# At two layer norms, low parts move from GpSimd to VectorE, and the in-place shift of the stream moves behind them

### What is the reference?

```python
def layer_norm(x, g, b):
    xf = x.astype(jnp.float32)
    mu = jnp.mean(xf, axis=-1, keepdims=True)
    xc = xf - mu
    var = jnp.mean(xc * xc, axis=-1, keepdims=True)
    y = xc * lax.rsqrt(var + LN_EPS) * g.astype(jnp.float32) + b.astype(jnp.float32)
    return y.astype(x.dtype)
...
    h = layer_norm(x, ln0_g, ln0_b)
    for l in range(DEPTH_2):
        proj = h @ w_in[l] + b_in[l]
...
        h = layer_norm(DEEPNORM_ALPHA * h + attn_out, ln1_g[l], ln1_b[l])
        u = jnp.square(jax.nn.relu(h @ w_ff1[l] + b_ff1[l]))
        ffn_out = u @ w_ff2[l] + b_ff2[l]
        h = layer_norm(DEEPNORM_ALPHA * h + ffn_out, ln2_g[l], ln2_b[l])
```

### Which lines change?

VectorE computes each low part as (normalised value + bias) - high part, two tiles behind its norms. GpSimd no longer takes part. ScalarE adds the bias to `h` in place only after all high parts of both halves, ahead of its splits of the next weight panels. The function `dve_ln` of the second norm calls `norm_split` in the same way. Beside this, several semaphores of GpSimd's loads are merged (they are not shown).

```diff
--- before.py
+++ after.py
@@ -705,13 +706,16 @@
             act.wait_ge(sem("normed"), 16 * m + 8 * s + k + 1)
             nc.scalar.activation(xa[:, k, 0, half(s)], h[:, k, half(s)], ACT.Identity, bias=col(b, k))\
                 .then_inc(sem("ln_hi"), 1)
-            act.wait_ge(sem("ln_hi"), 16 * m + 8 * s + k + 1)
+
+        def act_ln_h(act, m, s, k, b):
+            act.wait_ge(sem("ln_lo"), 16 * m + 8 * s + k + 1)
             nc.scalar.activation(h[:, k, half(s)], h[:, k, half(s)], ACT.Identity, bias=col(b, k)).then_inc(sem("ln_h"), 1)
 
-        def pool_ln_lo(pool, m, s, k):
-            pool.wait_ge(sem("ln_h"), 16 * m + 8 * s + k + 1)
-            nc.gpsimd.tensor_tensor(xa[:, k, 1, half(s)], h[:, k, half(s)], xa[:, k, 0, half(s)].bitcast(F32),
-                                    ALU.subtract).then_inc(sem("ln_lo"), 1)
+        def dve_ln_lo(dve, m, s, k, b):
+            dve.wait_ge(sem("ln_hi"), 16 * m + 8 * s + k + 1)
+            nc.vector.scalar_tensor_tensor(out=xa[:, k, 1, half(s)], in0=h[:, k, half(s)], scalar=col(b, k),
+                                           in1=xa[:, k, 0, half(s)].bitcast(F32), op0=ALU.add, op1=ALU.subtract)\
+                .then_inc(sem("ln_lo"), 1)
...
@@ -771,6 +775,8 @@
                 panel(first, j)
+                if s == "ffn2" and j == 0:
+                    act.wait_ge(sem("ln_h"), 32)
                 if s == "ffn2" and j < KC:
                     nc.scalar.activation(acc[:, j], h[:, j], ACT.Identity, scale=ALPHA, bias=col("b_ff2", j))\
...
@@ -1200,19 +1206,15 @@
-            for k in range(KC):
-                pool_ln_lo(pool, 0, 0, k)
-            for k in range(KC):
-                pool_ln_lo(pool, 0, 1, k)
...
@@ -1983,6 +1981,9 @@
             for k in range(KC):
                 act_ln_out(act, 0, 1, k, "ln0_b")
+            for s in range(2):
+                for k in range(KC):
+                    act_ln_h(act, 0, s, k, "ln0_b")
             for q in (4, 5, 6):
                 split_to("mix2_in", q)
...
@@ -2058,6 +2059,9 @@
             for k in range(KC):
                 act_ln_out(act, 1, 1, k, "ln1_b")
+            for s in range(2):
+                for k in range(KC):
+                    act_ln_h(act, 1, s, k, "ln1_b")
             for q in (4, 5, 6):
                 split_to("ffn2", q)
...
@@ -2469,6 +2473,15 @@
+            def norm_split(m, s, g, b, beside=lambda k: None):
+                for k in range(KC):
+                    dve_norm(dve, m, s, k, g)
+                    if k >= 2:
+                        dve_ln_lo(dve, m, s, k - 2, b)
+                    beside(k)
+                for k in (KC - 2, KC - 1):
+                    dve_ln_lo(dve, m, s, k, b)
+
@@ -2487,8 +2500,7 @@
             split_to("mix2_in", 0)
             dve_var_rs(dve, chain, 0, 0)
-            for k in range(KC):
-                dve_norm(dve, 0, 0, k, "ln0_g")
+            norm_split(0, 0, "ln0_g", "ln0_b")
             dve_post_rs(dve, chain, 3, 1)
             post3(1, 0)
             post3(1, 1)
@@ -2499,8 +2511,7 @@
             dve_var_rs(dve, chain, 0, 1)
-            for k in range(KC):
-                dve_norm(dve, 0, 1, k, "ln0_g")
+            norm_split(0, 1, "ln0_g", "ln0_b")
             for q in (4, 5, 6):
                 split_to("mix2_in", q)
```

More of the change, by code:

```diff
@@ L177 @@
 BLOCK_AT = [3, 3, 4, 5, 5, 6, 7, 7] + [8 + b for b in range(24)]
+POOL_IN = (2, 2, 2, 1)
 NA_END = [next(i for i in range(NA_PAIRS) if KC * c + KC - 1 in blocks_beside(i, 6, NA_PAIRS)) for c in range(6)]
@@ L1128, in _ @@
             pool.wait_ge(sem("pre_lo"), KC)
[L1129 to L1132, removed]
+            pool.dma_start(g_wg[:, :], gate_w).then_inc(sem("tables_in"), 16)
+            pool.dma_start(masks_in[:, :, :], mask).then_inc(sem("tables_in"), 16)
+            pool.dma_start(c_w2[:, :, :], cmp_w2).then_inc(sem("tables_in"), 16)
+            pool.dma_start(c_pos[:, :, :], cmp_pos).then_inc(sem("tables_in"), 16)
             pool.wait_ge(sem("cmp_zero"), 1)
@@ L1144, in load_w1 @@
                 pool.dma_start(c_w1[:, q % 2], cmp_w1[q // 2][:, CMP_STEP * (q % 2):CMP_STEP * (q % 2 + 1)])\
-                    .then_inc(sem(f"cmp_w1_in{q % 2}"), 16)
+                    .then_inc(sem(f"pool_in{q % 2}"), 16)
             pool.wait_ge(sem("v_turn"), 6)
@@ L1172, in _ @@
             pool.wait_ge(sem("h_ready"), 4 * KC)
-            pool.dma_start(wst[:, :, :], w_s).then_inc(sem("wst_in"), 16)
-            pool.dma_start(bs[:, :, :], b_s).then_inc(sem("sgu_in"), 16)
-            pool.wait_ge(sem("wst_in"), 16)
+            pool.dma_start(wst[:, :, :], w_s).then_inc(sem("pool_in2"), 16)
+            pool.dma_start(bs[:, :, :], b_s).then_inc(sem("pool_in3"), 16)
+            pool.wait_ge(sem("pool_in2"), 16)
             pool.affine_select(out=wst[:, :, :], in_=wst[:, :, :], compare_op=ALU.is_ge, fill=0.0, base=0,
@@ L1202, in _ @@
             pool.wait_ge(panel_done, BASE["ffn1"] + 64)
-            pool.dma_start(ropes[:, :, :], rope).then_inc(sem("rope_in"), 16)
+            pool.dma_start(ropes[:, :, :], rope).then_inc(sem("pool_in2"), 16)
             def load_rpb(hd):
-                pool.dma_start(t2[:, hd % 4], rpb[hd]).then_inc(sem(f"rpb_in{hd % 4}"), 16)
+                pool.dma_start(t2[:, hd % 4], rpb[hd]).then_inc(sem(f"pool_in{hd % 4}"), 16)
             for hd in range(4):
                 load_rpb(hd)
-            for k in range(KC):
-                pool_ln_lo(pool, 0, 0, k)
-            for k in range(KC):
-                pool_ln_lo(pool, 0, 1, k)
             def mask_rpb(hd):
-                pool.wait_ge(sem(f"rpb_in{hd % 4}"), 16 * (hd // 4 + 1))
+                pool.wait_ge(sem(f"pool_in{hd % 4}"), 16 * (POOL_IN[hd % 4] + hd // 4 + 1))
                 v = t2[:, hd % 4].rearrange("p (s c) -> p s c", c=NA_W)
@@ L1231, in _, with pool_ln @@
                 pool_item(pool, i, xs[:, c], tile(i))
-            def pool_ln(m, name, src, lo):
+            def pool_ln(m, name, src):
                 n0 = tail_base(name)[0]
                 pool_mean_full(pool, m, src, lambda k: (taken["dve"], READS["dve"][n0 - 4 + k + 1]))
-                if lo:
-                    for s in range(2):
-                        for k in range(KC):
-                            pool_ln_lo(pool, m, s, k)
-            pool_ln(1, "mix2_out", h, True)
-            pool_ln(2, "ffn2", acc, False)
+            pool_ln(1, "mix2_out", h)
+            pool_ln(2, "ffn2", acc)
         @block.tensor
@@ L1259, in gla_gate_logits @@
             def gla_gate_logits():
-                pe.wait_ge(sem("gate_w_in"), 16)
+                pe.wait_ge(sem("tables_in"), 64)
                 pe.wait_ge(taken["dve"], 1)
@@ L1384, in cmp_hidden @@
                 pe.wait_ge(sem("cmp_blocks"), q + 1)
-                pe.wait_ge(sem(f"cmp_w1_in{q % 2}"), 16 * (q // 2 + 1))
+                pe.wait_ge(sem(f"pool_in{q % 2}"), 16 * (q // 2 + 1))
                 i, second = divmod(q, 2)
@@ L2187, in _ @@
                 if i == 2:
-                    dve.wait_ge(sem("masks_in"), 16)
+                    dve.wait_ge(sem("tables_in"), 64)
                     for k, dst in enumerate((halfb, lowb, upb)):
@@ L2229, in cmp_blocks @@
                     dve.wait_ge(sem("cmp_zero"), 2)
-                    dve.wait_ge(sem("cmp_in"), 32)
+                    dve.wait_ge(sem("tables_in"), 64)
                 if second == 0:
@@ L2399, in mix_bias @@
                     dve.wait_ge(sem("wsum_out"), 1)
-                    dve.wait_ge(sem("sgu_in"), 16)
+                    dve.wait_ge(sem("pool_in3"), 16)
                 nc.vector.scalar_tensor_tensor(out=bmix[:, k], in0=wsum[:, k // 2], scalar=col("sgu_b", k), in1=bs[:, k // 2],
@@ L2538, in beside_na @@
                     if c == 0:
-                        dve.wait_ge(sem("rope_in"), 16)
+                        dve.wait_ge(sem("pool_in2"), 32)
                     if c < 5:
@@ L2549, in _ @@
             for k in range(KC):
+                if k == 0:
+                    dve.wait_ge(sem("ln_h"), 16)
                 nc.vector.tensor_scalar(h[:, k], h[:, k], ALPHA, col("b_out", k), ALU.mult, ALU.add)\
@@ L2571, in _, with dve_ln @@
             dve_split(dve, B + 4)
-            def dve_ln(m, name, src, g, following=None):
+            def dve_ln(m, name, src, g, b, following=None):
                 def split(q):
@@ L2586, in dve_ln, with beside @@
                 dve_var_rs(dve, chain, m, 0)
-                for k in range(KC):
-                    dve_norm(dve, m, 0, k, g)
+                def beside(k):
                     if k == 3:
@@ L2591, in dve_ln, with finish @@
                         split(1)
+                def finish(s, beside=lambda k: None):
+                    if b is not None:
+                        norm_split(m, s, g, b, beside)
+                        return
+                    for k in range(KC):
+                        dve_norm(dve, m, s, k, g)
+                        beside(k)
+                finish(0, beside)
```

(7 more changed lines are left out.)

### What did one profiled run look like?

How to read it: one execution, slowest core, us unless ns; L and a number is a source line. 1 busy time by engine, 2 the same in 40 slices (tenths; PEclk the granted TensorE clock), 3 DMA queues, 4 the chain that set the end, 5 groups by cost and what they waited for, 6 DMA issues and landing times.

```text
span 2122.8 us, 29785 instructions
## 1 busy us (share of the span) xinstructions
PE 2080.7 (98%) x11630; PEld 1751.3 (83%) x11630; DVE 1078.5 (51%) x1727; ACT 821.8 (39%) x1391; POOL 175.2 (8%) x154
## 2 busy tenths in 40 slices
PE   9999899999999999999999999899999999999997
PEld 7887688888888788889888888787888898888887
DVE  6557658343345637527443434647643645344344
ACT  6325545332233433324332232536554436233232
POOL 1001000200002001210200001311000111000000
PEclk9999999999999999999999999999999999999999
DMA  5222003333322322332333332232122323333321
GB/s 183 89 70 81 11 21 100 99 100 98 100 90 81 109 89 81 92 96 70 109 99 94 101 93 70 85 109 75 44 67 62 99 70 93 96 99 91 101 86 40
DMA packets 52052, 182.75 MB, mean 86 GB/s; under 512 B 5872, under 2 KB 8064, under 8 KB 51936
## 3 DMA queue, kind: packets, MB, share of 16 engines
q1 hardware_dynamic: 50112, 173.26, 26.8%
q0 software_dynamic: 1824, 7.85, 1.1%
HBM read 178.99 MB, written 2.10 MB: 85 GB/s over the span
## 4 chain that ended last, share of the span: by engine, by line
PE 89%; DVE 8%; ACT 2%; issue 1%; POOL 0%; ACTq 0%; DVEq 0%
PE ps L352 59%; PE ps L928 5%; PE ps L429 4%; PE ps L1590 3%; PE ps L1512 3%; PE ps L461 2%; PE ps L873 2%; PE ps L911 2%; PE ps L890 2%; DVE ring L325 1%; PE ps L688 1%; DVE acc L546 1%; DVE h L551 1%; PE ps L1366 1%; DVE xa L560 1%
## 5 line engine op out<-in xcount | busy, mean ns | idle before, releaser
L352 PE MATMUL ps<-xa,ring 128*128 128x512 f32 x3240 | 748.1, 391 | 0.0
L352 PEld LDWEIGHTS ps<-xa,ring 128*128 128x128 f32 x3240 | 606.1, 188 | 128.2 <-issue 2.4
L318 ACT ACTIVATE ring<-raw 128x1024 fp32r<-128x1024 f32 x320 | 336.6, 1054 | 491.1 <-PE ps L352 392.2
L325 DVE TENSOR_TENSOR ring<-raw,ring 128x1024 fp32r<-128x1024 f32 x320 | 409.2, 1281 | 208.2 <-ACT ring L318 207.6
L352 PE MATMUL ps<-xb,ring 128*128 128x512 f32 x2208 | 502.6, 389 | 0.0
L352 PEld LDWEIGHTS ps<-xb,ring 128*128 128x128 f32 x2208 | 414.5, 188 | 86.0
L808 DVE TENSOR_TENSOR ffsq<-relu 128x512 f32<-128x512 f32 x96 | 66.4, 691 | 181.7 <-ACT relu L767 181.6
L825 DVE TENSOR_TENSOR acc<-acc,ps 128x512 f32<-128x512 f32 x68 | 46.8, 688 | 197.0 <-PE ps L352 197.0
L461 PE MATMUL ps<-xa,ring 128*128 128x256 f32 x768 | 98.9, 288 | 10.8 <-DVE ring L325 3.5
L767 ACT ACTIVATE relu<-ps 128x512 f32<-128x512 f32 x64 | 38.1, 596 | 183.0 <-PE ps L352 182.8
L928 PE MATMUL ps<-xa,ring 128*128 128x512 f32 x432 | 108.1, 400 | 0.0
(11 more groups left out here) (336 smaller groups left out, 2069.0 us busy)
## 6 DMA issues: line engine op xcount, KB each, us to landing
raw<-in_stream SPq DMA_DIRECT2D x320, 512.0 KB, 3.6
t<-in_rpb POOLq DMA_DIRECT2D x8, 448.0 KB, 4.6
h<-in_x SPq DMA_DIRECT2D x8, 256.0 KB, 5.6
c_w<-in_cmp_w POOLq DMA_DIRECT2D x4, 512.0 KB, 4.3
out_y<-h SPq DMA_DIRECT2D x16, 128.0 KB, 1.9
cons<-in_con SPq DMA_DIRECT2D x1, 610.0 KB, 8.6
raw<-in_stream SPq DMA_DIRECT2D x2, 256.0 KB, 3.6
wst<-in_w_s POOLq DMA_DIRECT2D x1, 512.0 KB, 5.7
```

The source lines that it names most:

```text
L318: nc.scalar.activation(ring[:, m % RING, 0], raw[:, m % RING], ACT.Copy).then_inc(hi_done, 1)
L325: nc.vector.tensor_tensor(ring[:, m % RING, 1], raw[:, m % RING], ring[:, m % RING, 0].bitcast(F32), ALU.subtract).then_inc(lo_done, 1)
L352: mm = nc.tensor.matmul(bank[:, :], ring[:, n % RING, w, k * P:(k + 1) * P], operand[:, k, xx], start=(start and i == 0 and w == 0 and xx ...
```

### How fast was the old version?

| what | value |
|---|---|
| median of three runs | 2122.09 us (2121.94 to 2125.12) |
| the profiled execution | 2124.52 us, its span 2122.8 us |
| TensorE (PE) busy | 2080.7 us, 98% of the span |
| VectorE (DVE) busy | 1078.5 us, 51% |
| ScalarE (ACT) busy | 821.8 us, 39% |
| GpSimd (POOL) busy | 175.2 us, 8% |

### What was predicted before the run?

TensorE, busy for 98% of the span, was taken to bound the kernel. Terms of 4.1 + 0.6 + 0.2 = 4.9 us, and 1 us allowed for the clock, gave 2128.0 us, range 2124.8 to 2131.5.

### Did it help?

Run time stayed within half a per cent, up by 0.34%.

The changed kernel is slower by 0.34%: a ratio of 1.0034, 95% interval 1.0024 to 1.0044. Its median is 2131.20 us (8 runs, 2128.30 to 2133.57), beside 2124.82 us of the kernel before (8 runs, 2121.79 to 2125.67).

What follows compares the result with a forecast made beforehand.

Steps and rivals of the forecast that it cites:

- The forecast that it would be slower: Whole kernel: slower at a chance of 0.66, within 0.2% at 0.25, faster at 0.09.
- 4.1 us for eight low parts in the first half: First norm, first half: eight VectorE low parts ahead of the awaited weight split, with waits for high parts, about 4.1 us.
- The allowance of 1 us for TensorE's clock: First norm, first half: TensorE's longer idle may add time at the lower clock (1.2 GHz), 1 us allowed.
- The sooner starts: Four norm halves: norm's start to first product falls from 2.4 to about 1.7 us, each starting some 0.7 us sooner.
- The gathered shifts: Both second halves: sixteen shifts, 6.7 us, delay ScalarE's next weight splits; 0.6 us at first norm, 0.2 at second.

### Why was the prediction right in its direction and place, and wrong in the price of its main term?

**The main cause of the slower time.** In the first half of the first layer norm VectorE is the engine that TensorE waits for: it has norms, the previous post-norm and the weight splits to do there. The change gives it eight low parts more, and lets GpSimd's masks run beside them. TensorE's wait for the second weight panel's low part grew from 2.54 to 8.54 us, and this half, up to the next mean that TensorE forms, from 18.80 to 25.24 us: 6.44 of the 6.65 us that the profiled execution lost from these norms to the last ones. With this half alone put back as it was (and the masks later) it took 18.78 us, and the whole kernel 2123.96 us, where the kernel before took 2124.89 in the same comparison (ratio 0.9997, 0.9988 to 1.0007).

**The forecast that it would be slower held.** Predicted were 2128.0 us in a range of 2124.8 to 2131.5, that is 5.9 us more than the 2122.09 us known then. Measured were 2131.20 us, and 6.4 us more than the kernel before by the medians.

**The step that failed: 4.1 us for eight low parts in the first half.** The prediction priced them at 0.40 us each plus waits for ScalarE's high parts, and put nothing for what GpSimd does at that moment once its low parts are gone. GpSimd's four additions of position masks had waited, in program order, behind sixteen low parts, and started at 1377.22 us; in the changed kernel they start at 1336.31 and lie on top of VectorE's low parts. Three of those took 0.75, 1.78 and 1.94 us in place of 0.47. With the masks held back until the fifth weight panel behind the norm was multiplied, and nothing else changed, the half took 22.67 us in place of 25.24: the collision costs 2.57 us, from one trace of each kernel. What stays, 3.87 us, is the eight low parts, which let VectorE's second weight split start 3.46 us later than before (10.75 us after the first norm in place of 7.29), and some 0.4 us of slower clock (72 products in 10.81 us, before 10.40). So the low parts by themselves were priced somewhat too high, and the collision was missing: the split of the changed kernel starts 5.92 us later than before, where 4.1 were forecast.

**That the total came near was partly luck.** Forecast were 4.1 us for the first half, 0.6 and 0.2 for the shifts and 1 for the clock, 5.9 together. The traces show 3.46 for the low parts, 2.46 for the collision, 0.52 for the clock, 0.45 and -0.24 behind the first half, 6.65 together. The missing 2.46 us were mostly hidden by four terms that were too high by 1.71 us in all.

The Trainium skill, page "SBUF — State Buffer", section "Who interferes with whom", says that a VectorE instruction with two SBUF inputs contends with a GpSimd instruction that reads SBUF. The trace agrees: the low parts, which read two tensors from SBUF, were stretched to 1.94 us, and the norms between them, whose second tensor lies in PSUM, kept 0.47 us. So does the trace of the kernel before: VectorE's weight splits, which read two tensors from SBUF, took up to 3.15 us beside the same masks in place of 1.23. That row could have been read ahead of the change.

**The allowance of 1 us for TensorE's clock** lies within what the traces show. The granted clock fell to 0.50, the lower level of 1.2 GHz, behind the long wait, but it had fallen to 0.51 behind the shorter wait before. The same 72 products took 0.5 us more in the changed kernel; in the kernel with eight of the shifts moved later, which has the same code in this half and a wait of 8.53 us, they took 11.62 us, 1.2 more than before.

**The sooner starts were right:** 2.42 us from norm to first product were forecast to become about 1.7, and became 1.71 to 1.72 in three of the four halves (1.98 in the first one, beside the masks). As predicted the start in the first half is worth nothing, since TensorE then waits the longer for the weights; three starts of 0.70 us stay, 2.1 us in all.

**The gathered shifts took that back, as predicted, but a little less.** The change lets ScalarE do sixteen in-place shifts at once. They take 6.50 us ahead of the weight splits, and TensorE waits 1.02 and 1.01 us for the fifth weight panel behind the two norms. Predicted were +0.6 us in the first norm's second half and +0.2 in the whole second norm; measured were +0.45 (the fifth panel starts 50.35 us after the first norm in place of 43.46, less 6.44) and -0.24 (everything behind the first half grew by 0.21 us, 758.48 to 758.69). With eight of the sixteen shifts behind the splits both waits vanished, and the part behind the first half fell by 2.33 us.

**An assumption of mine about order was not borne out.** I took the loss for a matter of which weight panel is split first. With the masks late and the second panel's split moved ahead of most low parts, the half took 22.66 us, the same as without that move: TensorE's waits were 0.87 us shorter, one of 5.65 us standing one panel later, and its products took 0.87 us longer, the last 48 of them 8.53 us at a lower clock (0.50, then 0.75). So the clock took what the order had saved, in this one trace. Whether moving all three splits ahead would help was not tried, and how the 3.46 us divide between order and added work stays open.

### What carries over to other kernels?

Work taken off a chain of waits helps only where that chain ends last. Before giving an engine more to do, look for the stretch in which the others already wait for it, and price the work there. And when an engine loses a task, ask what its next instructions will now run beside: here freed GpSimd work came 40.91 us sooner (1377.22 to 1336.31) and cost 2.57 us in the one place where VectorE had no time to spare. Before, the same masks stretched five of VectorE's weight splits to 13.46 us, and TensorE did not wait for them.

### What was not expected of the hardware?

- A VectorE operation with two tensors from SBUF grew from 0.47 us to as much as 1.94 us beside GpSimd's additions (four in 8.79 us), while operations of the same form with one of the two in PSUM kept 0.47 us.
- A wait of 2.54 us was followed by 3.10 us at a granted clock of 0.51, and one of 8.54 us by 3.10 us at 0.50; a wait of 1.02 us left it at 1.00:

```profile
1389.30:1393.00 3.70, 3.70 (x16) 3.07 (x17) 2.12 (x2) 3.70 (x6) 0.00 (x0) 1.00 0.66 200
```

This is the changed kernel's window behind the fifth panel's wait at the first norm. After such a fall the clock came back at different times: its mean was 0.90 in the next 7.50 us of the changed kernel (1356.50 to 1364.00), and 0.75 in the next 5.30 us with the masks late and the second split moved ahead. With the same code as the changed kernel in this half and the same wait, but eight shifts moved later on, it was 0.81 in the next 8.40 us:

```profile
1357.50:1365.90 8.40, 8.40 (x61) 8.40 (x60) 3.11 (x7) 0.00 (x0) 0.00 (x0) 0.81 0.40 128
```

What sets the time of the return is not shown.
